# Rotary halves swapped by transfers inside SBUF instead of by matmuls, with sums alternating between two pairs of PSUM banks

## The diff under test

The permutation matmuls go. ScalarE, after it has scaled the halves into XG, issues transfers that copy each half from XG to the other half's partitions of ROT: two for "sk" and "sq", four for "pe" and "mq", 30 in all. VectorE waits for them and then multiplies. The sign of the swap moves into the sine table, which VectorE negates in part once. The freed banks 2 and 3 become a second pair for the sums, so that TensorE waits for the unit before the last. The squares get a semaphore step of their own ahead of the scaling. XG and ROT alternate by the count of turned units.

```diff
+        def turn(i):
+            return turns_before(i) % 2
+        def swaps_up_to(i):
+            return sum({"mk": 0, "pe": 4, "mq": 4, "sk": 2, "sq": 2}[kind]
+                       for k, (kind, _) in enumerate(UNITS[:i + 1]) if turn(k) == turn(i))
 # ScalarE, unit_squares (the branches for pe, mk and mq alike)
-                turned = [k for k in range(i % 2, i, 2) if UNITS[k][0] != "mk"]
-                if kind != "mk" and turned:
-                    act.wait_ge(uout_ready, turned[-1] + 1)
+                older = [k for k in range(i) if UNITS[k][0] != "mk"][-2:]
...
-                    act.activation(usq[b][:, 0:2, :], src, ACT.Square)
-                    last = act.activation(XG[:, b, :, :], src, ACT.Copy, scale=C[:, g:g + 1])
-                last.then_inc(usq_ready, 1)
+                    act.activation(usq[b][:, 0:2, :], src, ACT.Square).then_inc(usq_ready, 1)
+                    if len(older) == 2:
+                        act.wait_ge(uout_ready, older[0] + 1)
+                    act.activation(XG[:, turn(i), :, :], src, ACT.Copy, scale=C[:, g:g + 1]).then_inc(xg_ready, 1)
+                if kind != "mk":
+                    act.wait_ge(xg_ready, turns_before(i) + 1)
+                    v = turn(i)
+                    half = 32 if kind in ("pe", "mq") else 64
+                    heads_in = slice(0, 1) if half == 32 else slice(0, 2)
+                    for m0 in range(0, P, 2 * half):
+                        m1, m2 = m0 + half, m0 + 2 * half
+                        act.dma_start(ROT[v][m0:m1, heads_in, :], XG[m1:m2, v, heads_in, :]).then_inc(swapped[v], 16)
+                        act.dma_start(ROT[v][m1:m2, heads_in, :], XG[m0:m1, v, heads_in, :]).then_inc(swapped[v], 16)
 # VectorE, unit
+                    if kind != "mk":
+                        dve.wait_ge(swapped[v], 16 * swaps_up_to(i))
...
-                        dve.tensor_tensor(ROT[b], PS[:, 2:4, 0:T1], TAB[:, 3:4, :].to_broadcast([P, 2, T1]), ALU.mult).then_inc(us_read, 1)
+                            step.up(dve.tensor_tensor(ROT[v], ROT[v], TAB[:, 3:4, :].to_broadcast([P, 2, T1]), ALU.mult))
 # VectorE, once
+                for part_of, m0, m1 in ((3, 0, 64), (1, 0, 32), (1, 64, 96)):
+                    step.up(dve.tensor_scalar(TAB[m0:m1, part_of, :], TAB[m0:m1, part_of, :], -1.0, None, ALU.mult))
 # TensorE, unit
-                    if i and UNITS[i - 1][0] == "mk":
-                        pe.wait_ge(ums_ready, roots_before(i))
-                    elif i:
-                        pe.wait_ge(us_read, turns_before(i))
+                    a0 = 2 * b
+                    if i >= 2 and UNITS[i - 2][0] in KEYS:
+                        pe.wait_ge(ums_ready, roots_before(i - 1))
+                    elif i >= 2:
+                        pe.wait_ge(us_read, reads_before(i - 1))
...
-                    if kind in ("pe", "mq"):
-                        last = pe.matmul(PS[:, 2, 0:T1], swap64, XG[:, b, 0, :], start=True, stop=True)
-                    elif kind != "mk":
-                        for a in range(2):
-                            last = pe.matmul(PS[:, 2 + a, 0:T1], swap128, XG[:, b, a, :], start=True, stop=True)
                     last.then_inc(uss_done, 1)
```

More of the change, by code:

```diff
@@ L271, in program @@
         TAB = part(4, T1)
-        swap64, swap128 = part(P), part(P)
         cf = G[:, 0:5, :]
@@ L330, in program @@
         usq_ready, uss_done, ums_ready, uroot_ready, uout_ready = sem("usq_ready"), sem("uss_done"), sem("ums_ready"), sem("uroot_ready"), sem("uout_ready")
-        us_read, qms_ready, qroot_ready = sem("us_read"), sem("qms_ready"), sem("qroot_ready")
+        us_read, xg_ready, qms_ready, qroot_ready = sem("us_read"), sem("xg_ready"), sem("qms_ready"), sem("qroot_ready")
+        swapped = [sem(f"swapped{b}") for b in range(2)]
         ga_tanh, gate_ready, mr_ready, sink_done, s_done, nb_ready, e_done, p_ready = sem("ga_tanh"), sem("gate_ready"), sem("mr_ready"), sem("sink_done"), sem("s_done"), sem("nb_ready"), sem("e_done"), sem("p_ready")
@@ L409, in y_slot, with turns_before, reads_before @@
             return (n + NH) % (2 * NH)
+        def turns_before(i):
+            return sum(kind != "mk" for kind, _ in UNITS[:i])
+        def turn(i):
+            return turns_before(i) % 2
         def roots_before(i):
             return sum(kind in KEYS for kind, _ in UNITS[:i])
-        def turns_before(i):
-            return sum(kind != "mk" for kind, _ in UNITS[:i])
+        def reads_before(i):
+            return sum(kind not in KEYS for kind, _ in UNITS[:i])
+        def swaps_up_to(i):
+            return sum({"mk": 0, "pe": 4, "mq": 4, "sk": 2, "sq": 2}[kind]
+                       for k, (kind, _) in enumerate(UNITS[:i + 1]) if turn(k) == turn(i))
         block = ctx.enter_context(nc.Block())
@@ L428, in _ @@
             sp.dma_start(TAB[:], rope).then_inc(c_loaded, 16)
-            for i, m in enumerate((swap64, swap128)):
-                sp.dma_start(m, mats[:, i, :]).then_inc(c_loaded, 16)
             first = -(-(E_SLABS + O_RING) // RAW)
@@ L736, in unit_squares @@
                     act.wait_ge(uss_done, i - 1)
-                turned = [k for k in range(i % 2, i, 2) if UNITS[k][0] != "mk"]
-                if kind != "mk" and turned:
-                    act.wait_ge(uout_ready, turned[-1] + 1)
+                older = [k for k in range(i) if UNITS[k][0] != "mk"][-2:]
                 if kind == "pe":
-                    act.activation(SQPE[0:64], PE_[0:64], ACT.Square)
-                    last = act.activation(XG[:, b, 0, :], PE_[:], ACT.Copy, scale=C[:, C_KR:C_KR + 1])
+                    act.activation(SQPE[0:64], PE_[0:64], ACT.Square).then_inc(usq_ready, 1)
+                    act.activation(XG[:, turn(i), 0, :], PE_[:], ACT.Copy, scale=C[:, C_KR:C_KR + 1]).then_inc(xg_ready, 1)
@@ L743, in unit_squares @@
                 elif kind == "mk":
-                    last = act.activation(usq[b][:, 0:2, :], KN[:, pair, :], ACT.Square)
+                    act.activation(usq[b][:, 0:2, :], KN[:, pair, :], ACT.Square).then_inc(usq_ready, 1)
                 elif kind == "mq":
                     act.activation(usq[b][:, 0:2, :], QN[:, pair, :], ACT.Square)
-                    act.activation(usq[b][:, 2, :], QR[:, j, :], ACT.Square)
-                    last = act.activation(XG[:, b, 0, :], QR[:, j, :], ACT.Copy, scale=C[:, C_QR:C_QR + 1])
+                    act.activation(usq[b][:, 2, :], QR[:, j, :], ACT.Square).then_inc(usq_ready, 1)
@@ L749, in unit_squares @@
+                    act.wait_ge(uout_ready, older[0] + 1)
+                    act.activation(XG[:, turn(i), 0, :], QR[:, j, :], ACT.Copy, scale=C[:, C_QR:C_QR + 1]).then_inc(xg_ready, 1)
                 else:
                     src, g = (KS[:, 0:2, :], C_SK) if kind == "sk" else (QS[:, pair, :], C_SQ)
-                    act.activation(usq[b][:, 0:2, :], src, ACT.Square)
-                    last = act.activation(XG[:, b, :, :], src, ACT.Copy, scale=C[:, g:g + 1])
-                last.then_inc(usq_ready, 1)
+                    act.activation(usq[b][:, 0:2, :], src, ACT.Square).then_inc(usq_ready, 1)
@@ L1301, in unit @@
                     kind, j = UNITS[i]
-                    b = i % 2
+                    v = turn(i)
                     dve.wait_ge(uss_done, i + 1)
+                    a0 = 2 * (i % 2)
                     if kind in KEYS:
                         if kind == "mk":
-                            dve.scalar_tensor_tensor(RT[:], PS[:, 0:2, 0:T1], 1.0 / 192, SQPE[:, None, :].to_broadcast([P, 2, T1]),
+                            dve.scalar_tensor_tensor(RT[:], PS[:, a0:a0 + 2, 0:T1], 1.0 / 192, SQPE[:, None, :].to_broadcast([P, 2, T1]),
                                                      ALU.mult, ALU.add).then_inc(ums_ready, 1)
@@ L1309, in unit @@
                             dve.wait_ge(cf_ready, 5)
-                            dve.tensor_scalar(RT[:], PS[:, 0:2, 0:T1], 1.0 / 128, EPS, ALU.mult, ALU.add).then_inc(ums_ready, 1)
+                            dve.tensor_scalar(RT[:], PS[:, a0:a0 + 2, 0:T1], 1.0 / 128, EPS, ALU.mult, ALU.add).then_inc(ums_ready, 1)
                     elif kind == "pe":
-                        step.step(dve.tensor_scalar(SQPE[:], PS[:, 0, 0:T1], 1.0 / 192, EPS, ALU.mult, ALU.add))
+                        dve.tensor_scalar(SQPE[:], PS[:, a0, 0:T1], 1.0 / 192, EPS, ALU.mult, ALU.add).then_inc(us_read, 1)
@@ L1313, in unit @@
+                        dve.wait_ge(us_read, 1)
                     else:
                         n = 2 * j if kind == "mq" else NH + 2 * j
-                        dve.tensor_copy(qscale[0:96, n:n + 2, 0:2], PS[0:96, 0:2, 0:2])
-                        dve.tensor_copy(qscale[0:80, n:n + 2, 2:3], PS[0:80, 0:2, 2:3])
-                    if kind in ("pe", "mq"):
-                        dve.tensor_tensor(ROT[b][:, 0, :], PS[:, 2, 0:T1], TAB[:, 1, :], ALU.mult).then_inc(us_read, 1)
```

(46 more changed lines are left out.)

## What the kernel has to compute

```
def apply_rope(x, cos, sin):
    x1, x2 = jnp.split(x, 2, axis=-1)
    return concat([x1 * cos - x2 * sin, x1 * sin + x2 * cos], -1)

# windowed attention: 8 query heads, 2 key heads of 128
q = apply_rope(rms_norm(q, g_qn), cos, sin)
k = apply_rope(rms_norm(k, g_kn), cos, sin)
# latent attention: 8 heads of 128 + 64; the 64 are turned, the keys' 64 are shared by all heads
q = rms_norm(q, g_qn);  k = rms_norm(k, g_kn)
q = concat([q[..., :128], apply_rope(q[..., 128:], cos, sin)], -1)
k = concat([k[..., :128], apply_rope(k[..., 128:], cos, sin)], -1)
```

## Baseline

| what | value |
|---|---|
| time, median of 3 runs | 1600.31 us (1600.13 to 1600.53) |
| profiled execution | 1600.06 us, span 1598.2 us |
| PE, DVE, ACT busy in the span | 1575.5, 1126.8, 890.2 us |
| chain that ended last | PE 95%, DVE 3%, ACT 1% |
| PE at L1657 waiting for DVE L1306, 55 to 136 us | 3.4 us, once |
| PE at L1568 waiting for ACT L729, 55 to 136 us | 0.6 us, once |
| DVE busy, 50 to 136 us of the span | 68.75 of 86 us |
| ACT busy, 50 to 136 us of the span | 45.69 of 86 us |
| SBUF to HBM transfer of 128 KB, issue to landing | 2.0 us |
| weight slab of 512 KB, issue to landing | 4.3 us |

### Its profile

One profiled execution on the slowest core, in us unless ns is written; L12 is line 12 of the kernel. 1 busy time (PEld: TensorE's weight loads), 2 busy tenths in 40 slices (PEclk: granted clock), 3 DMA queues, 4 the chain that ended last, 5 costly groups with the idle time before them and its releaser, 6 DMA issues.

```text
span 1598.2 us, 32077 instructions
## 1 busy us (share of the span) xinstructions
PE 1575.5 (99%) x12422; PEld 1529.3 (96%) x12422; DVE 1126.8 (71%) x1714; ACT 890.2 (56%) x1397; POOL 51.0 (3%) x68
## 2 busy tenths in 40 slices
PE   8999999999999999999999999999999999999998
PEld 8988899999889999999999999999999999999997
DVE  5985677678778656697778656676657877775665
ACT  5655565478675444486555544464445755464443
POOL 0000000000011000003000000000000120000000
PEclk9999999999999999999999999999999999999998
DMA  6333224555444665555455665556554644656553
GB/s 222 119 106 117 66 80 129 169 181 161 140 171 144 198 194 178 181 164 164 146 184 161 197 195 182 183 178 196 182 183 158 198 140 139 200 180 195 175 184 117
DMA packets 73314, 262.09 MB, mean 164 GB/s; under 512 B 8144, under 2 KB 9680, under 8 KB 73232
## 3 DMA queue, kind: packets, MB, share of 16 engines
q1 hardware_dynamic: 69408, 246.89, 49.3%
q0 software_dynamic: 3824, 14.05, 2.6%
HBM read 259.86 MB, written 1.05 MB: 163 GB/s over the span
## 4 chain that ended last, share of the span: by engine, by line
PE 95%; DVE 3%; ACT 1%; issue 0%; POOL 0%; DVEq 0%; ACTq 0%; POOLq 0%
PE PS L1570 26%; PE PS L1568 26%; PE PS L1569 26%; PE PS L1819 3%; PE PS L1930 2%; PE PS L1763 1%; PE PS L1831 1%; PE PS L1753 1%; PE PS L1739 1%; PE PS L1742 1%; PE PS L1740 1%; DVE w_lo L994 1%; PE PS L1923 0%; PE PS L1922 0%; PE PS L1921 0%; PE PS L1657 0%
## 5 line engine op out<-in xcount | busy, mean ns | idle before, releaser
L1568 PE MATMUL PS<-YH,w_hi 128*128 128x256 f32 (+1 forms) x2748 | 789.7, 287 | 2.7 <-DVE YL L1014 1.7
L1570 PE MATMUL PS<-YH,w_lo 128*128 128x256 f32 (+1 forms) x2748 | 776.9, 283 | 0.0
L1569 PE MATMUL PS<-YL,w_hi 128*128 128x256 f32 (+1 forms) x2748 | 776.0, 282 | 0.0
L994 DVE TENSOR_TENSOR w_lo<-raw,w_hi 128x1024 fp32r<-128x1024 f32 x465 | 570.7, 1231 | 113.9 <-ACT w_hi L538 110.3
L538 ACT ACTIVATE w_hi<-raw 128x1024 fp32r<-128x1024 f32 x465 | 488.5, 1052 | 93.1 <-PE PS L1570 47.4
L1568 PEld LDWEIGHTS PS<-YH,w_hi 128*128 128x128 f32 x2748 | 518.8, 189 | 7.4 <-issue 4.1
L1569 PEld LDWEIGHTS PS<-YL,w_hi 128*128 128x128 f32 x2748 | 517.9, 188 | 2.5 <-issue 0.5
L1570 PEld LDWEIGHTS PS<-YH,w_lo 128*128 128x128 f32 x2748 | 519.5, 189 | 0.0
L1569 PE MATMUL PS<-hL,w_hi 128*128 128x256 f32 x832 | 233.0, 280 | 0.0
L1570 PE MATMUL PS<-hH,w_lo 128*128 128x256 f32 x832 | 232.9, 280 | 0.0
L1568 PE MATMUL PS<-hH,w_hi 128*128 128x256 f32 x832 | 232.5, 279 | 0.0
(11 more groups left out here) (299 smaller groups left out, 1418.6 us busy)
## 6 DMA issues: line engine op xcount, KB each, us to landing
raw<-stream SPq DMA_DIRECT2D x465, 512.0 KB, 4.3
work<-stream POOLq DMA_DIRECT2D x24, 512.0 KB, 4.6
X<-x SPq DMA_DIRECT2D x4, 272.0 KB, 3.6
out<-zf SPq DMA_DIRECT2D x8, 128.0 KB, 2.0
work<-rope SPq DMA_DIRECT2D x1, 544.0 KB, 6.9
work<-levels POOLq DMA_DIRECT2D x1, 512.0 KB, 4.0
work<-inv_count POOLq DMA_DIRECT2D x1, 512.0 KB, 4.7
work<-band POOLq DMA_DIRECT2D x1, 408.0 KB, 3.5
```

The source lines that it names most:

```text
L994: dve.tensor_tensor(w_lo[:, s.slot, :], raw[:, s.slot % RAW, :], f32(w_hi[:, s.slot, :]), ALU.subtract).then_inc(lo_ready, 1)
L1568: pe.matmul(to, wh, xh, start=start, stop=False, skip_group_check=True)
L1569: pe.matmul(to, wh, xl, start=False, stop=False, skip_group_check=True)
L1570: return pe.matmul(to, wl, xh, start=False, stop=stop, skip_group_check=True)
```

## Expected

TensorE was taken to set the time almost everywhere. Removed swaps (9.0 us), the wait (3.4 us) and slow clock (about 1 us) gave about 13 us; less 5 us given back, 8 us gain: 1592.3 us, range 1586.5 to 1598.0.

## On the chip

| | before | changed |
|---|---|---|
| median of 12 runs | 1600.67 us | 1597.62 us |
| lowest to highest | 1599.94 to 1601.14 us | 1595.53 to 1599.33 us |

What follows compares the result with a forecast made beforehand.

Steps and rivals of the forecast that it cites:

- The matmuls: Swap matmuls of "sk", "sq", "pe" and "mq" units leave TensorE's queue: 9.0 us saved, unless VectorE takes over.
- The wait of 3.4 us at the sums of the last windowed queries: TensorE's one wait for VectorE to read a "mk" unit's sums; a second pair of banks lets it go on.
- the slow clock behind that wait: Granted clock of 0.68 in 90 to 100 us; without the wait, about 1 us of slow row sums comes back.
- 5 us were said to be given back: Transfer issues delay ScalarE's evacuations, VectorE waits for landings, and part of the 13 us runs into VectorE's limited free time.
- only about 3 us free between 80 and 110 us: VectorE's free time there, apart from its wait for TensorE; part of the 13 us runs into it.
- the terms that the prediction had for the transfers: 30 issues cost ScalarE 15 us, mostly fitting; VectorE waits half to one us for landings in half of ten units.

## Review

### Why the prediction was wrong in its size

The main cause: the stage with the change is paced by VectorE, not TensorE, and the change left VectorE's work as it was. From its read of the first key pair's sums to that of the third it takes 19.9 us in the kernel before, in the changed one, and in all four variants that keep its load. The stretch also began no earlier: the first read stands at 72.7 us before and after the change, though TensorE began those sums 2.2 us earlier. So about 7 us of work taken off TensorE mostly became waiting. When ten reciprocals of 1.8 us on VectorE were cut to one column in both kernels, the change was worth 5.3 us (1596.87 to 1591.58 us) instead of 3.0 us. This shows VectorE's load as a cause, and not as the only one.

Which part of the change bought the 3.0 us is not resolved. With all the removed matmuls put back, no transfers, and the sums of queries and keys in banks apart, the kernel took 1598.48 us, 2.0 us less than the kernel before in the same session (1600.45 us). With the matmuls gone but all sums in one pair of banks it took 1599.06 us, 1.4 us less. Neither is clearly apart from the changed kernel's 1597.62 us. What is shown is that the ten units' swaps, put back together, cost about 1 us, far less than the 7 us that they are worth in TensorE's own time.

The balance up to the start of attention, in the profiled runs: the work taken away is worth about 7 us. A windowed unit with the slab behind it went from 5.07 to 4.22 us in one case and from 4.35 to 3.41 us in another, and a latent query unit from 6.55 to 6.07 us to the next, so 5 x 0.9 + 5 x 0.5 us. TensorE's waits rose from 5.1 to 8.9 us, and the clock missing in 80 to 120 us from 3.4 to 5.2 us: 7 - 3.8 - 1.8 = 1.4 us, and attention starts at 134.98 us instead of 136.40 us, 1.4 us earlier. The balance is rough and its agreement partly luck: for the kernel with one pair of banks for all sums (waits 7.7 us, 5.1 us of clock missing from 80 to 120 us) it gives 2.7 us, and attention started 0.9 us earlier.

Point by point:

- The matmuls were said to be worth 9.0 us, read as lengths in the chain of waits. They were worth about 7 us at the full clock. A piece's length in the chain is not the time by which what follows moves up when it goes.
- The wait of 3.4 us at the sums of the last windowed queries was said to vanish with a second pair of banks. It did, and this is the step that failed most: a wait of 3.7 us for ScalarE's evacuation took its place one slab later. ScalarE works in program order, and ahead of that evacuation stands a square root that needs VectorE's read of the third key pair, which ended at 93.3 us in both kernels (a square root, the high part of a weight slab, then the evacuation at 94.8 us). The banks bought the sums and one slab of products in that time, about 3.5 us, and not the wait.
- About 1 us was said to come back from the slow clock behind that wait. Instead more clock was missing: the granted clock was 0.83 in 90 to 100 us and 0.70 in 110 to 120 us, where it had been 0.68 and 1.00, so the lower of the two levels, 1.2 instead of 2.4 GHz, was granted for longer. Ahead of the falls TensorE had waited 3.7 us and 1.2 us. The second of these waits, too, goes back to VectorE: the chain to it runs over VectorE until 101.88 us, then over a weight slab's load of 3.4 us and an evacuation. With VectorE relieved the changed kernel waited at most 1.7 us and had no reduced stretch in 80 to 120 us. The length of a wait alone does not tell what the clock will do: the kernel before with the same relief waited 1.5 us at the sums of queries and was granted 0.83 in 90 to 100 us.
- 5 us were said to be given back, by the issue of transfers on ScalarE and by VectorE's waits for their landing. About that much was lost, but taking the transfers away did not bring it back. With no transfers at all the kernel took 1597.67 us, and with the issues on GpSimd 1597.90 us, both as the changed kernel. The longest wait for a landing (2.2 us, for a transfer that took 5.8 us while weights were loading) did hold VectorE just ahead of its 19.9 us. What it costs by itself stayed open: with no transfers the profiled run had a reduced clock at that point, and VectorE waited 1.5 us for TensorE instead.
- That VectorE had only about 3 us free between 80 and 110 us was seen, and was taken as a limit on part of the gain. It was the limit on most of it.

With VectorE relieved by the shorter reciprocals, 5.8 us of TensorE's waits remain in the changed kernel, all for ScalarE. The chain that ended last goes there over a transfer's landing (4.3 us) and four issues by ScalarE (2.5 us in all), so the terms that the prediction had for the transfers can count once VectorE paces less. No run measured what they cost there.

The Trainium skill, in "Perfetto Trace Analysis", section "Optimization Strategy", says that a kernel can have several regimes between which the most-contended engine changes. The trace of the kernel before agrees: over the span TensorE is 99% busy and VectorE 71%, yet in 80 to 90 us VectorE is busy 9.20 of 10 us, and TensorE's wait right behind it, 3.4 us from 90.0 us, is for VectorE.

The Trainium skill, in "DMA: Bandwidth & Descriptors", section "Anatomy of one DMA — SWDGE (gpsimd) path", gives about 2.0 us plus the bytes at 436 GB/s for one transfer issued by GpSimd. By that page a swap of 136 KB would take an estimated 2.3 us. The median here was 2.9 us issued by GpSimd, so the trace is higher; issued by ScalarE it was 3.2 us. The kernel's time was the same with either.

### What to carry to other kernels

When an engine that is busy all the time is given less to do, ask for the very next thing that it will wait for, and follow it to the engine that ends it: here both the old wait and the new one ended with the same read by VectorE. The second pair of banks moved the wait by the work that fitted in between, and didn't remove it, as a third engine in program order depended on the same event. A stretch in which another engine is over 90% busy, and whose length stays the same whatever is changed elsewhere (19.9 us in six kernels here), is the place to shorten.

### What the runs showed of the hardware

The change made the time less steady: 12 runs span 3.8 us (1595.53 to 1599.33 us), against 1.2 us before. The three runs with a mean granted clock of 0.996 took 1595.53, 1595.70 and 1596.89 us; the other nine, at 0.993 or 0.994, took 1596.72 to 1599.33 us. So the clock went with a difference in time as large as the gain. Which waits moved it is not shown, as only one execution of each kernel was profiled.

Issuing a transfer took ScalarE 0.5 to 0.6 us each time, 30 times, and moving the issues to GpSimd changed nothing in the time (1597.90 against 1597.62 us). One swap of 136 KB inside SBUF took 5.8 us from issue to landing while weight slabs were loading, where the median was 3.2 us.
